# Fox forget gates: fp32 matmuls from x with pre-scaled weights, token halves in separate array columns, placed inside the second query tile

### What does this kernel compute?

```python
def rmsnorm(x, g):
    y = xf * lax.rsqrt(jnp.mean(xf * xf, axis=-1, keepdims=True) + EPS)
    return (y * g.astype(jnp.float32)).astype(x.dtype)
...
def fox_mixer(hn, w_in, b_f, past):          # hn = rmsnorm(x, g_mix[0])
    proj = hn @ w_in
    q, k, v, fg, qm = jnp.split(proj, [MIX_WIDTH, 2 * MIX_WIDTH, 3 * MIX_WIDTH, 3 * MIX_WIDTH + N_HEADS], axis=-1)
    logf = jax.nn.log_sigmoid((fg + b_f).astype(jnp.float32))
    c = jnp.cumsum(logf, axis=1)
...
def fox_block(q, k, v, cq, ck, qpos, kpos):
    s = jnp.einsum('bqhd,bkhd->bhqk', q, k) * SCALE
    s = s + jnp.transpose(cq, (0, 2, 1))[..., :, None] - jnp.transpose(ck, (0, 2, 1))[..., None, :]
```

### What was edited?

The three-pass gate product is replaced by fp32 matmuls of `x` itself with weights that have been multiplied by the norm's gain, so neither `wf_hi` (ACT) nor `wf_lo` (POOL) is made. The gain goes into the weights in place by one DVE instruction of 128 x 96 elements, in turn 6 of the loop over the memory slabs, ahead of pt 6. The two token halves go into different columns of the array: half 0 writes PSUM partitions 0 to 11 of bank 0, half 1 partitions 64 to 75 of bank 1, with the halves taken in turn for each feature tile: 16 matmul calls instead of 48. The block stands in the middle of slab 9: four feature tiles of the slab, the gates, the other four. DVE's multiplication by `rstd` becomes two instructions of 12 x 288, since the halves lie on different partitions.

```diff
@@ POOL
-        pool.wait_ge(wf_hi_made, 1)
-        pool.tensor_tensor(wf_lo[:, :], wf_raw[:, :], wf_hi[:, :].bitcast(F32), ALU.subtract) \
-            .then_inc(wf_lo_made, 1)
@@ PE
             norm_sum(2 * layer, LAYER_USE[layer])
             if layer == 0:
-                pe.wait_ge(wf_lo_made, 1)
+                begin(s0 + 1, t0 + 1)
+                for k in range(KT // 2):
+                    passes(1, k, xg_hi[:, k, :], xg_lo[:, k, :], 1, k == 0, False)
+                pe.wait_ge(wf_made, 1)
                 pe.wait_ge(score_free, LAYER_USE[layer] + 2)
-                for h in range(2):
-                    for k in range(KT):
-                        parts = ((wf_hi, xg_hi), (wf_hi, xg_lo), (wf_lo, xg_hi))
-                        for n, (w, a) in enumerate(parts):
-                            mm = pe.matmul(score[0:HEADS, h, 0:HALF], w[:, k * HEADS:(k + 1) * HEADS],
-                                           a[:, k, h * HALF:(h + 1) * HALF],
-                                           start=(k == 0 and n == 0), stop=(k == KT - 1 and n == 2))
-                    mm.then_inc(score_ready, 1)
-            product(s0 + 1, t0 + 1, 1, 1, xg_hi, xg_lo)
+                for k in range(KT):
+                    for h in range(2):
+                        mm = pe.matmul(score[h * HD:h * HD + HEADS, h, 0:HALF], wf_raw[:, k * HEADS:(k + 1) * HEADS],
+                                       x[:, k, h * HALF:(h + 1) * HALF], start=k == 0, stop=k == KT - 1,
+                                       skip_group_check=True)
+                        if k == KT - 1:
+                            mm.then_inc(score_ready, 1)
+                for k in range(KT // 2, KT):
+                    mm = passes(1, k, xg_hi[:, k, :], xg_lo[:, k, :], 1, False, k == KT - 1)
+                mm.then_inc(slab_done, 1)
+            else:
+                product(s0 + 1, t0 + 1, 1, 1, xg_hi, xg_lo)
@@ ACT
-            if s == 6:
-                act.wait_ge(wf_in, 32)
-                act.activation(wf_hi[:, :], wf_raw[:, :], ACT.Copy).then_inc(wf_hi_made, 1)
@@ DVE
         for s in range(MKV_SLABS):
             layer, c = divmod(s, MKV_TILES)
+            if s == MKV_SLABS - 2:
+                dve.wait_ge(wf_in, 32)
+                by_tile = wf_raw[:, :].rearrange("p (k c) -> p k c", k=KT)
+                dve.tensor_tensor(by_tile, by_tile,
+                                  gain[:, 0:KT].rearrange("p (k c) -> p k c", c=1).to_broadcast([P, KT, HEADS]),
+                                  ALU.mult).then_inc(wf_made, 1)
             dve.wait_ge(slab_done, s + 1)
@@ DVE
-                dve.tensor_tensor(halves(y), score[0:HEADS, :, 0:HALF], halves(rstd[0:HEADS, :]), ALU.mult)
+                for h in range(2):
+                    rows, cols = slice(h * HD, h * HD + HEADS), slice(h * HALF, (h + 1) * HALF)
+                    dve.tensor_tensor(y[:, cols], score[rows, h, 0:HALF], rstd[rows, cols], ALU.mult)
                 dve.drain()
                 dve.sem_inc(score_free, 2)
-                dve.wait_ge(wf_in, 32)
```

More of the change, by code:

```diff
@@ L157, in build @@
     wf_raw = at("wf_raw", [P, KT * HEADS])
-    wf_hi = at("wf_hi", [P, KT * HEADS], F32R)
-    wf_lo = at("wf_lo", [P, KT * HEADS], F32R)
     bias_f = at("bias_f", [HEADS, 1])
@@ L236, in build @@
     wf_in = sem("wf_in")
-    wf_hi_made = sem("wf_hi_made")
-    wf_lo_made = sem("wf_lo_made")
+    wf_made = sem("wf_made")
     zeroed = sem("zeroed")
```

### What does the profiler show before the change?

The page is one execution under the profiler, slowest core; times in us unless marked ns, Lnnn a source line. Parts: engine busy times, 40 slices in busy tenths (PEclk is TensorE's granted clock), DMA queues, the critical chain, the costliest instruction groups (busy, mean ns, idle before and its releaser), DMA issues.

```text
span 1450.5 us, 25922 instructions
## 1 busy us (share of the span) xinstructions
PE 1406.3 (97%) x10252; PEld 1324.3 (91%) x10252; DVE 856.0 (59%) x1392; ACT 681.5 (47%) x1289; POOL 525.6 (36%) x292
## 2 busy tenths in 40 slices
PE   6899999999999999999999999989999999999997
PEld 5778888799999999999987888869999999999997
DVE  7655555423575567466765666672266555755666
ACT  5544444433352336223745777774324422542355
POOL 2512122054443353345551122113544434433444
PEclk9999999999999999999999999999999999999999
DMA  6224333122231232123221222211223223222313
GB/s 265 76 86 138 100 120 112 46 87 86 97 92 62 87 116 88 59 78 119 73 79 60 84 87 92 83 46 59 87 74 104 72 87 110 80 73 82 107 52 102
DMA packets 50462, 130.69 MB, mean 90 GB/s; under 512 B 5532, under 2 KB 13724, under 8 KB 50240
## 3 DMA queue, kind: packets, MB, share of 16 engines
q1 hardware_dynamic: 45712, 121.23, 25.3%
q10 hardware_dynamic: 4656, 8.21, 1.6%
HBM read 118.85 MB, written 10.57 MB: 89 GB/s over the span
## 4 chain that ended last, share of the span: by engine, by line
PE 86%; DVE 7%; ACT 4%; issue 1%; DVEq 1%; DMA 0%; POOL 0%; ACTq 0%; SPq 0%; POOLq 0%
PE acc L716 60%; PE score L1013 9%; PE out_ps L1013 4%; PE turned L821 3%; PE out_ps L850 2%; PE turned L1013 2%; PE score L783 1%; PE score L798 1%; ACT w_hi L1048 1%; DVE work_b L1466 1%; PE out_ps L861 1%; PE score L810 1%; DVE work_c L1436 1%; DVE d_lo L1628 1%; DVE f_lo L1618 0%
## 5 line engine op out<-in xcount | busy, mean ns | idle before, releaser
L590 POOL TENSOR_TENSOR w_lo<-w_raw,w_hi 128x1024 fp32r<-128x1024 f32 x142 | 345.3, 2432 | 656.9 <-ACT w_hi L1048 638.7
L716 PE MATMUL acc<-xg_hi,w_hi 128*128 128x288 f32 x2048 | 451.4, 302 | 0.8 <-POOL w_lo L590 0.8
L716 PE MATMUL acc<-xg_hi,w_lo 128*128 128x288 f32 x2048 | 438.6, 296 | 0.0
L716 PE MATMUL acc<-xg_lo,w_hi 128*128 128x288 f32 x2048 | 438.0, 296 | 0.0
L716 PEld LDWEIGHTS acc<-xg_hi,w_hi 128*128 128x128 f32 x2048 | 327.9, 189 | 16.6 <-issue 13.4
L716 PEld LDWEIGHTS acc<-xg_hi,w_lo 128*128 128x128 f32 x2048 | 329.7, 189 | 0.0
L716 PEld LDWEIGHTS acc<-xg_lo,w_hi 128*128 128x128 f32 x2048 | 329.2, 188 | 0.0
L1048 ACT ACTIVATE w_hi<-w_raw 128x1024 fp32r<-128x1024 f32 x146 | 154.4, 1058 | 363.4 <-PE acc L716 360.9
L1581 DVE TENSOR_TENSOR work_b<-work_b,rstd 128x576 f32<-128x576 f32 x44 | 94.5, 2148 | 39.5 <-ACT work_b L1255 39.5
L1013 PE MATMUL score<-f_hi,d_hi 128*128 128x288 f32 x352 | 104.8, 298 | 2.5 <-DVE x L1637 2.1
L1013 PE MATMUL score<-f_lo,d_hi 128*128 128x288 f32 x352 | 103.8, 295 | 0.0
(11 more groups left out here) (185 smaller groups left out, 2370.9 us busy)
## 6 DMA issues: line engine op xcount, KB each, us to landing
w_raw<-in_w_gu SPq DMA_DIRECT2D x88, 512.0 KB, 3.5
w_raw<-in_w_in SPq DMA_DIRECT2D x40, 512.0 KB, 3.5
w_raw<-in_w_out SPq DMA_DIRECT2D x16, 512.0 KB, 3.5
d_raw<-in_w_dn SPq DMA_DIRECT2D x16, 512.0 KB, 3.7
d_raw<-in_w_dn SPq DMA_DIRECT2D x32, 256.0 KB, 2.7
out_k_o<-kb ACTq DMA_DIRECT2D x12, 288.0 KB, 2.3
out_v_o<-vf_z ACTq DMA_DIRECT2D x12, 288.0 KB, 2.9
kb<-in_ck SPq DMA_DIRECT2D x12, 256.0 KB, 2.5
```

Source lines behind the costliest of these rows:

```text
L590: pool.tensor_tensor(w_lo[par][:, 0:cols], raw(s, par, cols), w_hi[par][:, 0:cols].bitcast(F32), ALU.subtract).then_inc(wlo_made, 1)
L716: mm = pe.matmul(acc[:, tpar, h, 0:c1 - c0], w[par][:, k * P:(k + 1) * P], a[:, c0:c1], start=first and n == 0, stop=last and n == 2)
```

### How long did it take before?

| what | value |
|---|---|
| median of 3 runs | 1452.50 us (1452.03 to 1453.01) |
| the profiled execution | 1452.33 us, of which 1450.5 us are the span that the trace covers |
| PE busy | 1406.3 us, 97% of the span |
| DVE, ACT, POOL busy | 59%, 47%, 36% |
| chain that ended last, by engine | PE 86%, DVE 7%, ACT 4%, the rest 3% |
| the 48 gate matmuls | 54.0 to 60.5 us from the span's start |
| slab 9 (query tile 1) | 60.3 to 66.8 us |
| first `front` of the attention | 68.7 us |

### What was expected?

The prediction took the end of the last gate matmul, which decides the attention's start, as the bound. `front` 3.0 us later plus 0.6 for the clock made 3.6 us on 1452.33, stated as 1456.0 us, range 1453.4 to 1457.6.

### Did it help?

Run time stayed within half a per cent, up by 0.31%.

The changed kernel takes **1456.8 us** (median of 8 runs, 1455.32 to 1457.77), the kernel before beside it 1452.67 us (8 runs, 1452.02 to 1455.24). The medians are 4.1 us apart; the ratio is 1.0031, 95% interval 1.0022 to 1.0040, so the change makes the kernel some 0.3% slower. The forecast was 1456.0 us, slower. The profiled execution took 1456.64 us, its span 4.3 us more than before.

The account below looks back on a forecast made before the run.

Parts of the forecast that it names:

- What bounds the kernel: Attention's start: set by when the last gate matmul ends, with 8.2 us of DVE and ACT work behind it.
- The multiplication: DVE's gain instruction in turn 6: waits for POOL's w_lo 8, ends at 45.0, making pt 6 2.4 us late.
- The rival in which DVE goes first: Turn 6: the multiplication gets SBUF ahead of w_lo 8, pt 6 0.2 late, about 1453.7 us; chance 0.17.
- Who waits for pt 6: ACT, then POOL's last sum of squares and w_lo 9: 1.9 us later, bounds 1.6 and 2.2.
- It gains 0.19 (43.43 to 43.62, wf_hi): ACT behind pt 6: dropping wf_hi saves 0.19 us, so its following tiles come 2.2 us later.
- The sum up to `front`: From w_lo 9 through half of slab 9, gates and `rstd` step: `front` starts 3.0 us later, at 71.7.
- The column pairs: Gate matmuls: the two halves run at once, 32 records as 16 pairs of 0.244 us, 3.9 us in all.
- the two pieces of the `rstd` step: DVE's multiplication by `rstd` as two instructions of 288 columns, 0.44 us each: +0.15 us.
- The clock: Behind PE's stop of about 4.7 us: granted clock falls to 0.50, costing 0.6 us, between 0 and 1.5.
- all its 3.4 us: Low-clock stretch, length taken from layer 1: if all 3.4 us fall on matmuls, 1.5 us are lost.
- the halves not at once: Gate matmuls: 32 records in a row, 7.8 us, 3.9 more on the path, 1459.9 us; chance 0.08.
- PE as the bound: Whole kernel: PE's saving of 2.2 us and the 0.99 us wait count, giving 1449.1 us; chance 0.03.

Follow-up runs that it names:

- e1: The changed kernel with the multiplication of the gate weights moved from turn 6 to turn 4 of the memory loop, where POOL is idle: 1454.56 us.
- e3: The changed kernel with both token halves writing the same twelve array columns (PSUM partitions 0 to 11): 1459.55 us.
- e2: The changed kernel with the new gate matmuls placed ahead of slab 9 instead of inside it, the multiplication staying in turn 6: 1452.06 us.
- e5: The changed kernel with both moves, the multiplication in turn 4 and the gates ahead of slab 9: 1450.10 us, 0.9986 of the kernel before.
- e6: As e5, with the gates written to the attention outputs' bank, free at that time: 1448.58 us, 0.9976 of the kernel before.
- e8: The same kernel as e4, run once more: 1457.22 us.
- e4: The changed kernel with 16 additional fp32 matmul calls, results unused, in PE's stop before the second scores: 1456.85 us.
- e9: The changed kernel with 8 additional fp32 matmul calls (32 instructions) in PE's stop, four at its start, four behind the cumulative sums: 1455.00 us.
- e10: e6 with 16 additional fp32 calls of 64 columns (64 instructions) in the stop before the second scores: 1450.52 us.

### Why was the prediction right, and where it was off?

**What bounds the kernel.** Right. PE's work fell by 2.4 us in the gates, and all of it and more went into PE's stop (1.42 to 4.76 us; 4.7 predicted). The attention's start moved with the last gate matmul in every experiment.

**The multiplication.** Right, and it decided the case: 2.42 us for 2.4, ending just behind w_lo 8, pt 6 at 44.93 for 45.0. The rival in which DVE goes first (0.1 to 0.2 us) does not occur; e1 shows that price in a place where POOL is idle, 0.26.

**Who waits for pt 6.** The mechanism was right, the size was not: w_lo 9 ends at 55.34, 1.32 us later than before, where I took 1.9 with bounds of 1.6 and 2.2. The step that failed is "It gains 0.19 (43.43 to 43.62, wf_hi)", the only thing that I let ACT make up. ACT's timeline after: its first tile behind pt 6, and its last square.

```profile
45.76 0.78 ACT L1069 ACTIVATE xg_hi<-x,gain 128x576 fp32r<-128x576 f32 x1 [4.02 <-DVE pt L1388]
...
50.14 0.67 ACT L1074 ACTIVATE work_c<-x 128x576 f32<-128x576 f32 x1
```

And ACT before, in between its two tiles of the earlier trace rows:

```profile
46.28 0.39 ACT L1097 ACTIVATE mv<-turned 128x256 f32<-128x256 f32 x1 [0.38 <-DVE pt L1383]
```

The first tile is 2.14 late (43.62 to 45.76), the last square 1.66 (48.48 to 50.14): ACT had a second wait of 0.38 us, for pt 7 and the issue of its store (0.34), which is gone in the changed kernel: pt 7 is 0.77 us later there (46.22), ACT 2.1, and the store is issued before ACT gets to it. I had not looked between the two ends of that row of work. POOL and DVE made up another 0.33, which the lower bound had allowed for.

**The sum up to `front`.** From the end of w_lo 9 to DVE's start it is 55.34 to 62.91, 7.57 us, for the 3.2 + 0.1 + 3.7 + 0.4 = 7.4 of the forecast. The column pairs were right to a hundredth (32 records start 58.78 to 62.4), the two pieces of the `rstd` step cost 0.18 for 0.15. `front` comes 2.73 late for 3.0.

**The clock.** The sign and place were right, the size was not: 1.79 us for 0.6, outside my upper end of 1.5. The step that failed is "all its 3.4 us": the length of the stretch was taken from one row of layer 1 behind a stop of 2.08 us, and here the stretch lasted 6.8 us. How I turned a stretch into time was not the fault. Of the 6.8 us, 6.42 fell on matmuls in the changed kernel. The four kernels at the lower clock line up by the PE time that falls into the stretch, against 14.98 us from front to values at full clock:

| kernel | PE's work at 0.50 | lost, front to values |
|---|---|---|
| after | 6.42 us | 1.77 us |
| e1 | 5.02 us | 1.18 us |
| e3 | 4.07 us | 0.72 us |
| e2 | 3.41 us | 0.45 us |

For about 3.4 us the loss is 0.45, near my 0.6. The rows for e1, of the stretch inside its stop and behind it, and for e2:

```profile
70.09:71.88 1.79, 0.00 (x0) 0.00 (x0) 1.35 (x5) 0.60 (x3) 0.00 (x0) 0.50 0.29 45
71.88:76.92 5.04, 5.02 (x20) 4.17 (x20) 3.42 (x10) 2.31 (x7) 2.37 (x1) 0.50 0.11 33
```

```profile
70.33:73.74 3.41, 3.41 (x16) 3.31 (x15) 2.82 (x7) 1.45 (x6) 2.38 (x1) 0.50 0.00 0
```

**The total.** The two errors, -0.27 at `front` and +1.2 at the clock, have opposite signs; the 3.6 us forecast against the 4.3 measured in the trace (4.1 in the medians) are nearer to each other than the second term deserves, and that is luck. The sum also has a slip: 1452.33 + 3.6 + 0.17 is 1456.1, not 1456.0.

**The rivals.** DVE going first fell by the 2.42 us row, the halves not at once by e3 (7.93 against 4.06), PE as the bound by the longer stop.

**Still open.** Why the granted clock fell in e2, whose stop before the second scores is 1.53 us, and not in e5 and e6, with stops of 1.55 and 1.54 at the same point of the program. The stop's length by itself doesn't decide it here, and no run was made to separate what does. The row that the forecast of the clock rested on is no firmer: behind the stop of 2.08 to 2.09 us in layer 1 the granted clock is 0.50 in eight of the twelve traces and stays at 1.00 in the other four (after, e5, e6, e8).

### What carries over to other kernels?

A small instruction is priced by what runs beside it: place one that reads two SBUF operands on DVE where POOL is idle, and look at what is queued behind it. When the end of a block releases a long chain on other engines, work that does not feed the chain belongs behind the block, even if the wait it would have filled comes back; saved matmul time otherwise turns into a stop, and a stop can be paid a second time through the clock. And when an edit loses or gains time far from where it was made, look for a transfer there that has company which it did not have before.

### What did the runs show of the hardware that was not expected?

- Behind a stop of 4.5 to 4.8 us the granted clock was 0.50 for 6.8 us (after, e1, e3), twice as long as the 3.4 us behind the shorter stops in e2 and in layer 1. Filling the stop with work whose results nobody uses kept it at 1.00 (e4, e9), at no cost on the path.
- 64 more PE instructions cost e6 1.9 us by the medians and 2.1 in the trace, none of it where they stand. In either layer an instruction packet came to lie on a weight transfer that the path waits for, and the eight packets of the transfer that ran behind it landed late: 0.8 us in one layer, 0.9 to 1.0 in the other. The remaining 0.4 us went with the clock in layer 1, which the 64 instructions are not shown to have moved. The Trainium skill, "Runtime: NRT & Kernel Launch", section "Instruction fetch mechanics", says that an engine's program is fetched in blocks of 16 KiB by a DMA queue and that crossing a boundary is mostly hidden. The size agrees with the packet on q8 (0.02 MB); by e10 the cost is not hidden when the fetch meets a transfer that is waited for.
- The memory loop began up to 1.9 us later in one execution than in another (32.33 in e10, 34.23 in e1), which is as large as the effects that were looked for. With it subtracted, four traces with the same program up to there (after, e4, e8, e9) have their first `front` at 71.45 to a hundredth.
